# One waiting engine at the end, and matmuls without a use in the planned pauses of TensorE

## The edit

`barrier` now queues waits on SyncE alone: first the DMA semaphores that no engine has waited for up to their last count, then the four engines' semaphores, and the four `yout` semaphores last. The other engines get no waits at the end. `emit` now puts an extra group of matmuls ahead of a TensorE step wherever the plan leaves TensorE idle for over 1 us before that step and the step begins before 150 us of planned time: 7 matmuls (128x128 by 128 columns, `ident` by `ident`) for each microsecond of the planned pause, up to 56, into the free PSUM bank whose last use ended earliest. Nothing reads them. The first such group also waits for the normalised subtile `xn2`.

```diff
-    def barrier(self):
-        targets = [("p_" + e, self.prog[e]) for e in ENGS if self.prog[e] > 0]
-        targets += [("d_" + s, c) for s, c in self.dma_cnt.items()]
+    def barrier(self, outs):
+
+        met = {}
         for e in ENGS:
-            w = self.waited[e]
-            waits = []
-            for sk, val in targets:
-                if sk == "p_" + e:
-                    continue
-                if w.get(sk, 0) < val:
-                    w[sk] = val
-                    waits.append((sk, val))
-            if waits:
-                self.q[e].append((waits, None, None))
+            for sk, val in self.waited[e].items():
+                met[sk] = max(met.get(sk, 0), val)
+        waits = [("d_" + s, c) for s, c in self.dma_cnt.items() if s not in outs and met.get("d_" + s, 0) < c]
+        waits += [("p_" + e, self.prog[e]) for e in ENGS if self.prog[e] > 0 and e != "sp"]
+        waits += [("d_" + s, self.dma_cnt[s]) for s in outs]
+        self.q["sp"].append((waits, None, None))
...
-    def emit(self, S, how):
-        for i in self.order(*how):
+    def emit(self, S, how, fill=None, until=0.0):
+
+        order = self.order(*how)
+        began = dict(self.out)
...
+        last = 0.0
+        for p, i in enumerate(order):
             eng, fn, reads, writes, us, rank, sem, mb, tb, port, _lag, _soft, kills = self.steps[i]
+            if eng == "pe":
+                gap = began[i] - last
+                if fill is not None and gap > 1.0 and began[i] < until:
+                    busy = {k.bank for k in opened if opened[k] < p <= closed[k]}
+                    shut = {b: max([self.end[order[closed[k]]] for k in opened if k.bank == b and closed[k] < p], default=0.0)
+                            for b in range(8) if b not in busy}
+                    if shut:
+                        b = min(shut, key=lambda q: shut[q])
+                        S.op("pe", fill(b, int(7 * min(gap, 8.0))), ["ident"] if last > 0.0 else ["ident", "xn2"], [f"ps{b}"])
+                last = self.end[i]
...
-        N.emit(S, HOW)
-        S.barrier()
+        def fill(b, n):
+            def fn(e):
+                ins = None
+                for _ in range(n):
+                    ins = e.matmul(ps[b][:, 0:P], lhsT=ident[:], rhs=ident[:], start=True, stop=True)
+                return ins
+            return fn
+
+        N.emit(S, HOW, fill, 150.0)
+        S.barrier([f"yo{s}" for s in range(4)])
         S.emit(nc, st)
```

More of the change, by code:

```diff
@@ L429, in order @@
         return [i for i, _t in self.out]
-    def emit(self, S, how):
-        for i in self.order(*how):
-            eng, fn, reads, writes, us, rank, sem, mb, tb, port, _lag, _soft, kills = self.steps[i]
+    def emit(self, S, how, fill=None, until=0.0):
+        order = self.order(*how)
+        began = dict(self.out)
+        opened, closed = {}, {}
+        for p, i in enumerate(order):
+            for k in set(self.steps[i][2] + self.steps[i][3]):
+                if isinstance(k, Bank):
+                    opened.setdefault(k, p)
+                    closed[k] = p
+        last = 0.0
+        for p, i in enumerate(order):
+            eng, fn, reads, writes, us, rank, sem, mb, tb, port, _lag, _soft, kills = self.steps[i]
+            if eng == "pe":
[8 more added lines that the diff above has]
+                last = self.end[i]
             rd = [k.key if isinstance(k, Bank) else k for k in reads]
```

## The program it belongs to

```python
mod = silu(c) @ w_ada + b_ada
sh1, sc1, gt1, sh2, sc2, gt2 = split(mod, 6)
h = rmsnorm(x, norm_mix_g) * (1 + sc1) + sh1
x_rnn, y_rnn, u_pool, g_a, g_b = split(h @ w_in, 5)
hr = rg_lru(causal_conv(x_rnn), ...)              # a scan over the sequence
branch_a = (gelu(y_rnn) * hr) @ w_branch_a
branch_b = multiscale_pool(u_pool, ...) @ w_branch_b
merged = sigmoid(g_a) * branch_a + sigmoid(g_b) * branch_b
x = x + gt1 * (merged @ w_out)
h = rmsnorm(x, norm_mlp_g) * (1 + sc2) + sh2
x = x + gt2 * (square(relu(h @ w_up)) @ w_down)
return rmsnorm(x, final_g)
```

## Where the time went without the edit

| | before |
|---|---|
| time, median of 3 | 1195.91 us (1193.9 to 1196.95) |
| the profiled execution: its time | 1194.25 us |
| the profiled execution: span of the slowest core | 1192.7 us |
| PE busy | 1066.4 us (89%) |
| DVE, ACT, POOL busy | 716.0, 685.6, 244.4 us |
| chain that ended last: PE, DMA, issue | 77%, 7%, 4% |
| `yout` transfer, issue to landing | 2.7 us |

### Its profile

One profiled execution on the slowest core, in us unless ns is written; L12 is line 12 of the kernel. 1 busy time (PEld: TensorE's weight loads), 2 busy tenths in 40 slices (PEclk: granted clock), 3 DMA queues, 4 the chain that ended last, 5 costly groups with the idle time before them and its releaser, 6 DMA issues.

```text
span 1192.7 us, 17083 instructions; the slowest of 8 cores (1187.3 to 1192.7 us)
## 1 busy us (share of the span) xinstructions
PE 1066.4 (89%) x5262; PEld 495.2 (42%) x5262; DVE 716.0 (60%) x1060; ACT 685.6 (57%) x1054; POOL 244.4 (20%) x307
## 2 busy tenths in 40 slices
PE   0356698999999899899799999999999999999994
PEld 0123344444444344344344444444444444444441
DVE  4557988853666969778786685037311647162444
ACT  2267899566879687648787047830355130545463
POOL 2413353112404134112221022000000000030145
PEclk9988798999999999999899999999999999999997
DMA  9999777763256494424226413604032140010013
GB/s 277 224 199 195 187 186 182 208 177 106 45 150 126 70 226 84 115 40 129 45 98 208 172 72 74 104 1 71 15 57 35 37 68 5 1 53 19 19 71 124
DMA packets 46233, 127.37 MB, mean 107 GB/s; under 512 B 3888, under 2 KB 11456, under 8 KB 43840
## 3 DMA queue, kind: packets, MB, share of 16 engines
q1 hardware_dynamic: 21920, 90.82, 23.3%
q0 software_dynamic: 24224, 35.46, 21.8%
HBM read 144.93 MB, written 29.37 MB: 146 GB/s over the span
## 4 chain that ended last, share of the span: by engine, by line
PE 77%; DMA 7%; issue 4%; DVE 4%; ACT 3%; SPq 2%; POOL 1%; DVEq 0%; ACTq 0%; POOLq 0%
PE ps L583 75%; DMA w_x<-w_in 3%; DMA xt<-xin 2%; DMA ada<-w_adaT 2%; SPq L551 2%; DVE xr L565 1%; ACT a L557 1%; PE ps L663 1%; DVE a L565 1%; PE ps L916 1%; POOL stat L572 1%; ACT poolB L557 0%; PE ps L1098 0%; DVE xrb L565 0%; DVE xn L565 0%
## 5 line engine op out<-in xcount | busy, mean ns | idle before, releaser
L565 DVE TENSOR_TENSOR ps<-ps,gtb 128x512 f32<-128x512 f32 x160 | 111.7, 699 | 253.2 <-PE ps L583 253.1
L583 PE MATMUL ps<-h2T,wup 128*128 128x512 bf16 x1024 | 223.5, 379 | 0.2 <-ACT h2T L557 0.2
L583 PE MATMUL ps<-wdn,ff 128*128 128x512 bf16 x1024 | 222.6, 379 | 0.0
L557 ACT ACTIVATE ps<-ps 128x512 f32<-128x512 f32 x128 | 74.1, 584 | 183.3 <-PE ps L583 182.6
L565 DVE SCALAR_TENSOR_TENSOR xr<-ps,vecs,xr 128x510 f32<-128x510 f32 (+2 forms) x192 | 135.4, 740 | 58.1 <-ACT xr L557 54.9
L583 PEld LDWEIGHTS ps<-wdn,ff 128*128 128x128 bf16 x1024 | 100.3, 98 | 120.7 <-issue 0.2
L583 PEld LDWEIGHTS ps<-h2T,wup 128*128 128x128 bf16 x1024 | 99.8, 98 | 119.9 <-issue 0.3
L565 DVE TENSOR_TENSOR x<-ps,x 128x512 f32<-128x512 f32 x160 | 110.3, 691 | 15.8 <-DVE ps L565 1.2
L572 POOL TENSOR_TENSOR thi<-thi,a 128x1024 f32<-128x1024 f32 x32 | 79.0, 2476 | 177.7 <-ACT a L557 101.7
L565 DVE TENSOR_TENSOR_SCAN a<-thr,hst,thi 128x512 f32<-128x512 f32 x64 | 85.8, 1376 | 17.3 <-POOL thi L572 17.2
L572 POOL TENSOR_SCALAR stat<-stat 128x1 f32<-128x1 f32 x65 | 18.2, 280 | 344.0 <-ACT xn L557 192.6
(11 more groups left out here) (125 smaller groups left out, 1437.4 us busy)
## 6 DMA issues: line engine op xcount, KB each, us to landing
wTb<-w_adaT SPq DMA_DIRECT2D x32, 512.0 KB, 5.6
xt<-xin SPq DMA_DIRECT2D x29, 512.0 KB, 8.3
ada<-w_adaT SPq DMA_DIRECT2D x16, 512.0 KB, 18.5
x<-xin SPq DMA_DIRECT2D x16, 512.0 KB, 10.6
yout<-x SPq DMA_DIRECT2D x16, 512.0 KB, 2.7
wdn<-w_dn POOLq DMA_DIRECT2D x6, 1024.0 KB, 15.1
wup<-w_up POOLq DMA_DIRECT2D x6, 1024.0 KB, 15.8
q_h<-hTm SPq DMA_DIRECT2D x4, 1024.0 KB, 7.3
```

Of the source, the lines that this page charges most:

```text
L557: N.add("act", lambda e: e.activation(out=out() if callable(out) else out, in_=in_() if callable(in_) else in_, func=func, **kw), reads=re ...
L565: return m(**args)
L583: ins = e.matmul(ps[tok.bank][:, lo:hi], lhsT=l, rhs=r, start=(first and i == 0), stop=(last and i == n - 1))
```

## On the chip

About level: a run takes 0.48% less time than it did.

| | before | after |
|---|---|---|
| median of 16 runs each | 1194.94 us | 1189.38 us |
| ratio after to before, 95% interval | | 0.9952 (0.9941 to 0.9964) |
| span of the slowest core in the profile | 1192.7 us (core 3) | 1187.2 us (core 2) |
| end of the last VectorE instruction on that core | 1182.59 us | 1182.82 us |
| from there to the end of the span, each of the 8 cores | 10.1 us | 4.3 us |

The kernel became 0.48% faster (0.36% to 0.59%); 0.48% of 1194.94 us is 5.7 us. The table already says where: the slowest core of either profile ends its computing at nearly the same time (0.2 us apart), and the stretch behind that, called the tail from here on, is 5.8 us shorter on every core.

The account below looks back on a forecast made before the run. Transfers and VectorE were taken to bound most of the first 136 us, and mostly the barrier the idle 6.7 us at the end. Gains of 4 + 1.5 = 5.5 us gave 1190.4 us, range 1185.5 to 1195.5 us.

Parts of the forecast that it names:

- its two terms: Gains forecast at the kernel's two ends: 4 us from the closing barrier, 1.5 us from TensorE's clock at the start.
- The end: After the last computing instruction: 6.7 us without work or traffic, mostly put down to the barrier; 4 us counted as gained.
- a hundred GpSimd waits about 0.1 us apart: Closing barrier: GpSimd's semaphore waits from 1182.6 us would reach about 1192 us, near the end of the span.
- The start: Where TensorE carries the chain at a low clock, matmuls in its pauses gain 1.5 us.
- I count half, 1.5 us: Low-clock TensorE work would take about 3 us less at full rate; half counted, as planned pauses may not be real.
- The feared other side: Around 120 to 200 us fillers delay chain work, 6.3 us per full group; two give about 1204 us; slower 0.08.

## Afterwards

### Why the prediction was right

The main cause of the gain is at the end alone: GpSimd no longer walks through a list of 67 waits after the last computing, and so is done 5.8 us earlier with the instruction that closes its part of the program, a DRAIN of 5.55 us. With the new waiting alone the kernel took 0.9947 of the time before (0.9932 to 0.9963), and the stretch from the last VectorE instruction to the end of the span fell from 10.1 to 4.3 us on every core. With the matmuls without a use alone it took 0.9994 (0.9985 to 1.0004). With GpSimd's old list put back beside the new waiting, and nothing else, the 10.1 us were back. With the old lists on all engines but GpSimd it was 7.3 us, held by TensorE's list: for the whole gain the other lists had to go too.

- **Time and direction.** The prediction was 1190.4 us with 1185.5 to 1195.5 us, faster by over 0.3%; measured were 1189.38 us and 0.48%. The forecast sum was 5.5 us, the measured gain 5.7 us. That it came out so close is luck: its two terms erred in opposite ways.
- **The end: right in kind, mis-sized.** The step counted 4 us for shorter semaphore lists; it was 5.8 us. Its picture was a hundred GpSimd waits about 0.1 us apart that reach nearly to the end of the span. GpSimd had 67, the last at 1186.9 us, and when the list stood twice, 67 more waits added 0.061 us each. So the old tail of 10.1 us is 4.3 us of GpSimd's waits, 5.55 us of its DRAIN and 0.25 us to close. The prediction had no DRAIN in it. With five waits left on GpSimd the tail was 8.5 to 8.6 us, not 4.3 us: it had only to wait for the output's landing before its DRAIN could start.
- **What the gain consists of.** Before, GpSimd finished its waits 4.3 us behind the last VectorE instruction; after, its last computing instruction ends 1.5 us ahead of it. That is 5.8 us, the whole gain. After, GpSimd still holds the end: on all 8 cores the end lies 5.8 us behind its last computing instruction and 0.23 us behind its DRAIN, while SyncE, which waits for the output, is through 1.2 to 1.35 us before that DRAIN ends. So the output's landing is not what the end waits for. With the output landing when it does now, an earlier finish of GpSimd could gain at most those 1.2 to 1.35 us, an estimate; no run tried it.
- **The start: this term failed.** The step "I count half, 1.5 us" for TensorE at the higher clock brought nothing that could be found. The time with the matmuls without a use alone cannot shut it out (its interval reaches 1.8 us faster), but the first matmul behind the stretch in question came no earlier: at 152.2 us in the mean of the cores, and at 151.9 us before. The clock did rise: from 115 to 145 us the granted clock was 0.77 before (core 3) and 0.89 after (core 2), and transposes took 67 ns instead of 113 ns. But TensorE waits there for ScalarE's steps, so faster matmuls save little, and the added ones stood in the way. Six of the twelve groups wait for all that the real step behind them waits for, since a group writes into the same PSUM bank as that step. The last three such groups lengthened the stretch from a release near 120 us to a fixed matmul near 140 us: 21.1 us with them in the kernel after, 19.7 us with them left out. Part of that 1.4 us may be the difference between two profiles, as the stretch took 20.4 us in the kernel before, which has none of them.
- **The feared other side.** Planned pauses that are not real ones, at 6.3 us for a full group: the mechanism was there, in small. The group of 26 put off the step behind it by 2.7 us, and about half of that or more was regained by the end of the stretch.

On TensorE the Trainium skill, "TensorE: Matmul & The Clock Gate", section "Loop structure matters more than you think", says that dense matmuls keep the clock up and waits between them let it drop. The traces agree: 0.77 with pauses, 0.89 with fillers. They also show that here, where ScalarE ends TensorE's waits, the higher clock alone brought nothing that could be measured.

### What to carry to other kernels

Look at the stretch behind the last computing instruction, at each engine's last waits in it and at its closing DRAIN: in every run here the engine whose DRAIN ended last held the end. Let one engine wait for the output, and let it not be the one whose DRAIN is long; here GpSimd cost 4.2 us by waiting for the same landing that SyncE waited for. Work that is to fill a pause must need less than the step behind it: if it takes that step's buffer, it waits for that step's release, and then it is in the way.

### What the runs showed of the hardware

- GpSimd's DRAIN at the end of the program took 5.55 us in every run in which GpSimd's waits came last (with 5, 67 and 134 waits). Without waits it started beside GpSimd's last computing instruction and ended 5.6 us behind that. The DRAINs of TensorE, ScalarE, VectorE and SyncE took 0.01 to 0.02 us where nothing was left to run. What GpSimd does in its DRAIN no record shows.
- The span ended 0.22 to 0.23 us behind the last engine's DRAIN in every run: 5.8 us behind GpSimd's last wait wherever GpSimd waited at the end, and 0.3 us behind TensorE's last wait where TensorE was last.
- The Trainium skill, "Runtime: NRT & Kernel Launch", section "The ~15µs preamble/postamble breakdown", lists a barrier of about 1.5 us, in which all engines are waited for, behind a kernel. No run here shows it: the spans end with the program's own last waits.
- Waits that are met already are not free: 0.061 us each on GpSimd. TensorE needed 6.9 us from the last VectorE instruction to its last wait (1176.59 to 1183.5 us with GpSimd's list dropped), for 66 waits of which all but the first come after that instruction: some 0.11 us each, an estimate. ScalarE took 4.4 us for 82 before, about half of that each.
- With the long lists on TensorE, ScalarE, VectorE and SyncE the last output landed 3.3 to 3.8 us after its issue, without them 2.6 to 2.9 us, on all 8 cores of each profile. Why is not shown.
